# Attention kernel: five PSUM banks for U, a query piece loaded in halves, and row sums spread out again on VectorE

### Which function is being tuned?

```python
def reference(...):                                   # SEQ = D_MODEL = 1024, one layer
    c_act = jax.nn.silu(c)
    mod = c_act @ ada_w[0] + ada_b[0]                 # 1024 x 6144
    sh1, sc1, g1, sh2, sc2, g2 = split(mod, 6)
    h = rms_norm(x) * (1.0 + sc1) + sh1
    x = x + g1 * mlstm_mixer(h, ...)                  # q, k, v, o, gates = h @ w_in; 4 heads
    h = rms_norm(x) * (1.0 + sc2) + sh2
    x = x + g2 * swiglu(h, w_gate_up, w_down)         # D_FF = 2816
    return rms_norm(x) * final_norm_w

def mlstm_mixer(h, w_in, b_if, norm_w, w_out):
    ...
    num = s_inter * (q @ c_prev) + p @ v              # p = exp(decay - max) * (q k^T), causal
    hc = num / max(abs(den), exp(-m_t))
    return (rms_norm(hc) * norm_w * sigmoid(o)) @ w_out
```

### Which lines change?

The U tiles go round five PSUM banks in place of two. The second query piece is loaded in two halves, one ahead of the last `ada_first` piece and one behind it; in the last modulation ScalarE does the 128 columns of the core's own rows first, and the queries then wait for these alone. `row_columns` and `row_maxima` each come one step later among the output gates. Of the 32 additions on VectorE, 12 instead of 15 now stand ahead of the first score, 8 instead of 9 among the slot pairs, 5 instead of 6 among the sums, and 7 instead of 2 beside the low halves of w_out, up to two behind each. The w_out loads move behind later `ada_rest` loads (17, 20 and 23 in place of 13, 15 and 19), and the last two gate pieces go behind the third w_out piece and the first three feed-forward pieces.

```diff
--- before.py
+++ after.py
@@ -81,13 +81,15 @@
 ROWS_STEPS = 16
 
 DVE_BOTH = (1, 3, 5)
-ROWS_AFTER = 4
+ROWS_AFTER = 5
 
 GATES_WITH = {2: (1,), 3: (2,), 4: (3,), 5: (4,), 6: (5,), 7: (6,)}
 Q_WITH = {3: (0, 1), 4: (2,), 5: (3,), 7: (4,)}
 
-ROWS_TURN, ROWS_FIRST = 5, 10
-ROWS_WITH = {0: 2, 1: 3, 4: 4}
+ROWS_TURN, ROWS_FIRST = 5, 7
+ROWS_WITH = {0: 1, 1: 3, 2: 1, 4: 3}
+ROWS_SUMS = {2: 1, 3: 1, 4: 1, 5: 1, 6: 1}
+ROWS_LOWS = (2, 2, 2, 1)
 
 AHEAD = 4
 SLOT_PAIRS = ((0, 1), (2, 3), (4, 5), (6, 7), (8,))
@@ -95,10 +97,11 @@
 FEW = 16 * (2 * NQUAD + 2)
 
 NROWS = NREST + KD
+LOADS_BEHIND = {17: WOUT, 20: WOUT + 1, 23: WOUT + 3}
 
 ROW_BANK = (5, 7)
 COL_BANK = 4
-U_BANK = (6, 7)
+U_BANK = (6, 7, 2, 3, 1)
 SUM_PAIR = (3, 1, 2, 0)
 ROWSUM_BANK = 1
 HEAD_BANK = (6, 7, 2, 3)
@@ -234,7 +237,7 @@
         a0_mm, rows0_ok, mod1_mm, mod1_ok = sem("ada0_mm"), sem("rows0_ok"), sem("mod1_mm"), sem("mod1_ok")
         m_x, slot_ok, small_ok, vn_ok, t_in = sem("modulated"), sem("slot_ok"), sem("small_ok"), sem("vn_ok"), sem("tanh_rows_in")
         border_ok, wgc_ok, b2_mm = sem("border_ok"), sem("wgc_ok"), sem("b2_mm")
-        w_H, w_L = sem("w_H"), sem("w_L")
+        w_H, w_L, wq_in = sem("w_H"), sem("w_L"), sem("wq_half_in")
         q_mm, q_ok, g_mm, o_mm, th_ok = (sem(n) for n in ("q_mm", "q_ok", "gates_mm", "o_mm", "th_ok"))
         g_act, rows_ok, row_mm, a_ok, thr_ok = (sem(n) for n in ("gates_act", "rows_ok", "row_mm", "decay_cols_ok", "thr_ok"))
         u_mm, u_act = sem("u_mm"), sem("u_act")
@@ -383,19 +386,25 @@
                 first(k)
                 if k == 3:
                     load(WQ)
-            load(WQ + 1)
+                if k == KD - 2:
+                    sp.dma_start(raws[WQ + 1][:, 0:PIECE // 2], stream[WQ + 1][:, 0:PIECE // 2]).then_inc(wq_in, 16)
+            sp.dma_start(raws[WQ + 1][:, PIECE // 2:PIECE], stream[WQ + 1][:, PIECE // 2:PIECE]).then_inc(it_in[WQ + 1], 16)
             for i in range(WK, WV):
                 load(i)
             for n in range(NREST):
                 rest(n)
-                if n in (RESTS + 1, RESTS + 3, RESTS + 7):
-                    load(WOUT + (n - RESTS) // 2)
+                if n in LOADS_BEHIND:
+                    load(LOADS_BEHIND[n])
             for i in range(WV, WV + 4):
                 load(i)
-            for j in range(4):
+            for j in range(2):
                 gate_piece(j)
             load(WOUT + 2)
-            for i in range(FF, NITEM):
+            for i in range(FF, FF + 3):
+                load(i)
+            for j in range(2, 4):
+                gate_piece(j)
+            for i in range(FF + 3, NITEM):
                 load(i)
             sp.wait_ge(e_out, 1)
             sp.dma_start(out[:, 0:HALF], x2[:, 0:HALF]).then_inc(out_done, 16)
@@ -503,8 +512,11 @@
                     act.wait_ge(xt_act, NSLOT - len(DVE_BOTH))
                     act.wait_ge(xt_dve, NSLOT + len(DVE_BOTH))
                 act.wait_ge(mod1_ok, k + 1)
-                nc.scalar.activation(xT[:, k, :], xT[:, k, :], ACT.Identity, scale=mod1[:, 2 * k:2 * k + 1],
-                                     bias=mod1[:, 2 * k + 1:2 * k + 2]).then_inc(m_x, 1)
+                for part in ((OWN,), (slice(0, P - BLK), slice(P + BLK, NP))) if k == KD - 1 else ((slice(0, NP),),):
+                    for cols in part:
+                        ins = nc.scalar.activation(xT[:, k, cols], xT[:, k, cols], ACT.Identity, scale=mod1[:, 2 * k:2 * k + 1],
+                                                   bias=mod1[:, 2 * k + 1:2 * k + 2])
+                    ins.then_inc(m_x, 1)
 
 
 
@@ -519,7 +531,7 @@
                                      bias=1.0).then_inc(g_act, 1)
             for d in range(KD):
                 act.wait_ge(u_mm, d + 1)
-                nc.scalar.copy(U[:, d, :], B[U_BANK[d % 2]][:]).then_inc(u_act, 1)
+                nc.scalar.copy(U[:, d, :], B[U_BANK[d % len(U_BANK)]][:]).then_inc(u_act, 1)
             act.wait_ge(row_mm, 1)
             act.wait_ge(a_ok, 1)
             nc.scalar.activation(thr[:], B[7][:, 64 + NDC:64 + NDC + NH], ACT.Exp).then_inc(thr_ok, 1)
@@ -859,13 +871,11 @@
                     dve.wait_ge(th_ok, 2)
                     dve.wait_ge(nw_in, 16)
                     nc.vector.scalar_tensor_tensor(th[:], th[:], 1.0, nwb[:], ALU.add, ALU.mult).then_inc(gate_ok, 1)
-                if d in (2, 4, 6):
-                    add_rests(2)
+                add_rests(ROWS_SUMS.get(d, 0))
                 f_sum(d)
             for i in range(4):
                 low(WOUT + i)
-                if i == 0:
-                    add_rests(2)
+                add_rests(ROWS_LOWS[i])
             assert not rest_left
             dve.wait_ge(den_mm, 1)
             dve.wait_ge(thr_ok, 1)
@@ -1030,7 +1040,7 @@
             def gates(k):
                 if k == 0:
                     pe.wait_ge(wgc_ok, 3)
-                pe.wait_ge(m_x, k + 1)
+                pe.wait_ge(m_x, k + 1 + (k == KD - 1))
                 for j in range(NQUAD):
                     rows_ = slice(QUAD * j, QUAD * (j + 1))
                     start, first, last = P + CHUNK * j, k == 0, k == KD - 1
@@ -1045,7 +1055,9 @@
             def queries(k):
                 if k == 0:
                     pe.wait_ge(b1_ok, 2)
-                if k % 4 == 0:
+                if k == 4:
+                    pe.wait_ge(wq_in, 16)
+                if k in (0, 6):
                     wait_raw(pe, WQ + k // 4)
                 w = raws[WQ + k // 4][:].rearrange("p (k h n) -> p k h n", k=4, h=NH)
                 for h in range(NH):
@@ -1087,11 +1099,11 @@
 
             def u_tile(d):
                 wait_raw(pe, WK + d // 4)
-                if d >= 2:
-                    wait_u(pe, d - 2)
+                if d >= len(U_BANK):
+                    wait_u(pe, d - len(U_BANK))
                 w = raws[WK + d // 4][:].rearrange("p (h n) -> p h n", h=NH)
                 for h in range(NH):
-                    ins = nc.tensor.matmul(as_heads(B[U_BANK[d % 2]][:])[:, :, h, :], w[:, h, d % 4 * P:(d % 4 + 1) * P],
+                    ins = nc.tensor.matmul(as_heads(B[U_BANK[d % len(U_BANK)]][:])[:, :, h, :], w[:, h, d % 4 * P:(d % 4 + 1) * P],
                                            qT[:, h, :].rearrange("p (a b) -> p a b", a=2), start=True, stop=True,
                                            skip_group_check=True)
                 ins.then_inc(u_mm, 1)
```

### What does the profiler show before the change?

How to read it: one execution, slowest core, us unless ns; L and a number is a source line. 1 busy time by engine, 2 the same in 40 slices (tenths; PEclk the granted TensorE clock), 3 DMA queues, 4 the chain that set the end, 5 groups by cost and what they waited for, 6 DMA issues and landing times.

```text
span 306.5 us, 3723 instructions; the slowest of 8 cores (301.2 to 306.5 us)
## 1 busy us (share of the span) xinstructions
PE 274.0 (89%) x1350; PEld 218.2 (71%) x1350; DVE 217.8 (71%) x285; ACT 159.6 (52%) x232; POOL 17.6 (6%) x42
## 2 busy tenths in 40 slices
PE   0767788699999999699999999899999999999990
PEld 0644665594478888588888788688888888888880
DVE  0794111199793799989999658879877798778934
ACT  5794325640191553233047374885675557756723
POOL 8002000200230000001000000000000000000000
PEclk9999999978898888788888888998888888889897
DMA  6999999999999999957569999999999999900001
GB/s 174 313 325 340 329 340 342 337 337 328 318 340 288 326 317 356 336 212 222 223 187 276 309 354 326 323 335 343 318 338 341 343 333 327 314 0 0 3 0 68
DMA packets 15234, 83.83 MB, mean 274 GB/s; under 512 B 2380, under 2 KB 2540, under 8 KB 7408
## 3 DMA queue, kind: packets, MB, share of 16 engines
q1 hardware_dynamic: 13968, 81.68, 80.5%
q0 software_dynamic: 960, 1.63, 2.3%
q10 hardware_dynamic: 288, 0.27, 0.3%
HBM read 83.04 MB, written 0.52 MB: 273 GB/s over the span
## 4 chain that ended last, share of the span: by engine, by line
PE 55%; DMA 18%; DVE 12%; SPq 6%; issue 5%; ACT 2%; DVEq 0%
PE W L996 37%; DMA raw<-stream 10%; DMA rest<-ada_rest 8%; PE W L1159 6%; PE W L1188 6%; SPq L362 4%; PE W L1161 3%; DVE acc L711 2%; DVE xnL L823 2%; SPq L379 2%; PE W L1052 1%; DVE PT L811 1%; PE W L1268 1%; DVE mod L935 1%; DVE PLH L830 1%
## 5 line engine op out<-in xcount | busy, mean ns | idle before, releaser
L683 DVE TENSOR_TENSOR low<-raw,high 128x2048 fp32r<-128x2048 f32 x37 | 83.5, 2288 | 14.4 <-ACT high L477 14.4
L477 ACT CAST high<-raw 128x2048 fp32r<-128x2048 f32 x37 | 69.4, 1915 | 17.6 <-PE W L1161 15.1
L996 PE MATMUL W<-high,h2H 128*128 128x512 f32 x88 | 38.5, 437 | 0.8 <-DVE h2L L950 0.8
L996 PE MATMUL W<-low,h2H 128*128 128x512 f32 x88 | 37.5, 426 | 0.0
L996 PE MATMUL W<-high,h2L 128*128 128x512 f32 x88 | 37.4, 426 | 0.0
L1128 PE MATMUL W<-U,xT 128*128 128x256 f32 (+1 forms) x144 | 37.4, 431 | 0.0
L1128 PEld LDWEIGHTS W<-U,xT 128*128 128x128 f32 x144 | 31.6, 219 | 6.0 <-issue 0.5
L711 DVE SCALAR_TENSOR_TENSOR acc<-rest,cact,acc 128x1024 f32<-128x1024 f32 x22 | 28.1, 1278 | 8.5 <-DMA rest<-ada_rest 6.9
L1159 PE MATMUL W<-PLH,xnH 128*128 128x512 f32 x72 | 29.7, 449 | 2.5 <-DVE PLH L830 2.5
L1007 PE MATMUL W<-ident,xn 128*128 128x128 f32 x72 | 11.5, 316 | 12.8 <-DVE xn L738 12.8
L996 PEld LDWEIGHTS W<-high,h2H 128*128 128x128 f32 x88 | 18.7, 213 | 5.0 <-issue 1.6
(11 more groups left out here) (181 smaller groups left out, 424.3 us busy)
## 6 DMA issues: line engine op xcount, KB each, us to landing
raw<-stream SPq DMA_DIRECT2D x49, 1024.0 KB, 16.2
rest<-ada_rest SPq DMA_DIRECT2D x24, 512.0 KB, 23.1
ada<-ada_first SPq DMA_DIRECT2D x8, 1024.0 KB, 25.4
xn<-x SPq DMA_DIRECT2D x9, 512.0 KB, 10.9
gate<-ada_gates SPq DMA_DIRECT2D x4, 1024.0 KB, 5.1
nwb<-norm_w POOLq DMA_DIRECT2D x1, 512.0 KB, 11.4
x_own<-x POOLq DMA_DIRECT2D x2, 256.0 KB, 4.0
fwb<-final_w POOLq DMA_DIRECT2D x1, 512.0 KB, 11.2
```

The lines of the kernel that those rows point to most:

```text
L477: nc.scalar.copy(highs[i][:], raws[i][:]).then_inc(w_H, 1)
L683: nc.vector.tensor_tensor(lows[i][:], raws[i][:], highs[i][:].bitcast(F32), ALU.subtract).then_inc(w_L, 1)
L996: ins = nc.tensor.matmul(out_ap, lhs[a], rhs[b], start=first and i == 0, stop=last and i == 2, skip_group_check=True)
```

### How long did it take before?

| | |
|---|---|
| time, median of 3 runs | 307.22 us (306.4 to 308.21) |
| the profiled execution | 308.46 us, span 306.5 us on its slowest core |
| spans of the 8 cores | 301.2 to 306.5 us |
| PE busy | 274.0 us (89%) |
| DVE busy | 217.8 us (71%) |
| ACT busy | 159.6 us (52%) |
| moved by DMA | 83.83 MB, mean 274 GB/s |
| the chain that ended last | PE 55%, DMA 18%, DVE 12% of the span |

### What did the forecast say?

It took VectorE to bound the kernel between 75 and 156 us. A 12 us loss behind the sums less 10 us gained ahead, about 2 us slower, less perhaps 1 us from a higher clock, gave 308.3 us, range 303.5 to 312.0.

### What happened to the run time?

Change in run time: +2.9%.

The changed kernel took 316.28 us (median of four runs, 313.74 to 317.44) against 307.44 us for the kernel before on the same chip: a ratio of 1.0288, 95% interval 1.0206 to 1.037, so 8.8 us slower. Some executions are slow, with one half of the cores over 1% longer at a lower granted clock; medians and ratios here are of the others. The span of the slowest core went from 306.5 to 314.2 us.

What follows compares the result with a forecast made beforehand.

Steps and rivals of the forecast that it cites:

- the end of the sums would come 10 us earlier: Weighted sums: with 12 additions ahead, weighting begins near 92.2 instead of 102.50, so the sums end at 146, not 155.8.
- the loss behind the sums would be 12 us: From sums to first transposed head: third gate piece behind four loads, head at t0 + 30.7 instead of t0 + 18.4.
- the query halves would delay the last `ada_first` piece by 1.5 us and be worth nothing: Ahead of the queries: half a load of delay, about 1.5 us; decay rows and VectorE's additions still set this stretch.
- five banks for U would be worth nothing: U stretch: the banks remove TensorE's 2.6 us wait, but decay rows and VectorE's additions set the stretch: worth nothing.
- the pause would give back 1 us through a higher clock: After TensorE's pause: a higher granted clock gives back perhaps 1 us.
- The strongest rival named: Behind the sums: gate pieces land sooner than an in-order queue allows, VectorE carries five more additions (6.5 us), 301 us; faster 0.29.

### Why was the prediction wrong?

The prediction was 308.3 us with a range of 303.5 to 312.0; measured were 316.28 us. It saw both movements, an earlier end of the weighted sums and a longer way from there to the first gated head, and had both sizes off, on the same side. The step that failed most is the first: it took VectorE to bound the kernel until the end of the sums, and TensorE bounded it there.

**The main cause of the slowdown** is the tail: seven additions among the low halves of w_out, of which the last four need the third and the fourth gate piece, and these wait in the load queue behind the third w_out piece and three feed-forward pieces that only the end of the sums releases. VectorE idled 9.5 us for the third piece, TensorE 15.7 us for the first head (core 7). Put alone into the kernel before, on a chip with a faster clock (about 0.95 granted where the first chip granted about 0.88), this tail cost 13.3 us (313.70 against 300.45 us), more than the whole change lost there (5.3 us). Two parts of it were separated at the faster clock, by the mean time from the end of the sums to the first head: 31.7 us in the changed kernel, 24.1 with the two gate pieces ahead of the feed-forward pieces, 19.2 with the additions and gate pieces as before. So about 7.6 us are the place in the queue and 4.9 us the moved additions and their order, which also holds back the third gate piece: with the gate pieces forward it could be issued only 6.8 us behind the sums, when VectorE had freed its buffer. The moved additions are no pure loss, as the sums ended 3.8 us earlier for them (146.6 against 150.4).

**That the end of the sums would come 10 us earlier** was the step that failed most. It came 6.2 us earlier as the mean of the cores (156.0 to 149.9). The prediction held that VectorE bounds the kernel from 75 to 156 us, and let its head start pass to the end unchanged. The head start was 7.8 us at the first weighting (103.1 to 95.3), and 4.8 us at the weights of slots 6 and 7 (128.2 to 123.4), since VectorE now waited for the scores of TensorE: 3.0 us as the mean of the cores (0.95 and 1.90 on core 7), where in the kernel before it waited for none. The trace of the kernel before already showed how full TensorE was: on core 7 it had only 2.5 us of waiting for VectorE in that stretch and 2.6 us for the copies of U, 5.1 us in all, and its scores ran without a gap, 95 matmuls in 24.5 us or 4.1 us for the 16 of one slot. In the changed kernel the 144 score matmuls took 36.6 us, 87.6 to 124.2, and TensorE waited for nothing from there to the end of the sums (core 7).

TensorE's own landmarks, as means of the eight cores, say where the 6.2 us came from. Its first matmul for U came 4.3 us later (57.1 to 61.4), which used up what the stretch of U saved (11.7 to 7.7 us, of which 2.6 us are the wait for the copies). So its first matmul of the sums came only 0.4 us earlier (123.3 to 122.9). The sums themselves took 26.8 us instead of 32.7: 2.6 us by the wait that is gone, and 3.2 us with a higher granted clock, 0.98 over 128 to 151 us on core 7 where before it was 0.82 over 128 to 156 us. On the chip with the faster clock VectorE waited for no score in the changed kernel, and TensorE waited 2.1 us for VectorE; there the same stretch gained 8.4 us.

**That the loss behind the sums would be 12 us** had the mechanism right, a gate piece queued behind four loads that the sums themselves release, and the size short: the mean was 14.8 us (17.0 to 31.8). On core 7 the third gate piece was used 21.1 us behind the end of the sums, where 18.6 had been worked out: the first of the loads took 7.1 us instead of 6.3, and the four behind it 3.5 us each instead of 3.1. With only the third w_out piece ahead of it, the gate piece was used 12.7 us behind the sums. (In that kernel the piece was also held for its buffer, until 6.8 us behind the sums.) On this, the Trainium skill, page "DMA: Bandwidth & Descriptors", section "Queues, rings and completion order", states that each DMA engine takes the descriptors of a ring in ring order; the trace agrees, by 20.7 us behind four loads against 12.7 us behind one, both on chips with the faster clock.

**That the query halves would delay the last `ada_first` piece by 1.5 us and be worth nothing**: the delay was 3.2 us (below) and the query result came 4.4 us later, but at the faster clock it cost nothing that could be measured. With the halves undone the ratio to the kernel before was 1.0182 against 1.0186, and the first weighting came 0.4 us earlier, since VectorE then waited 4.6 us for the loads of its additions (1.91 + 2.71, core 0). The price fell on TensorE at the slower clock: its first matmul for U came 4.3 us later, and from there to the end of the sums it waited for nothing. So the halves may have taken up to about 4 us of the missing gain there; this is an estimate from these rows, and was not tried. The first weighting, too, came at 96.41 on core 7 and not at 92.2 as forecast, with no wait for a load: the last step on the decay rows ahead of it started at 80.05 in place of 73.82.

**That five banks for U would be worth nothing**: at the faster clock, two banks gave 1.0227 (1.0178 to 1.0276) against 1.0186 (1.0126 to 1.0245), which does not tell the two apart, with the sums ending at 145.5 against 146.2 us; the bank wait of 2.6 us only took the place of one for VectorE (2.1 us down to 0.2). At the slower clock it stays open in the same way: TensorE waited for nothing there, so by an estimate up to 2.6 us may have been the banks' doing.

**That the pause would give back 1 us through a higher clock**: from the first gated head to the end of the core's span the mean was 131.2 us before (304.2 less 173.0) and 130.6 after (312.2 less 181.6). That is 0.6 us.

Together: 10 us expected and 6.2 measured, 12 expected and 14.8 measured, 1 expected and 0.6 measured; these three differences are 7.0 us of the 8.0 us by which the forecast was short. The strongest rival named, gate pieces that land sooner than the queue allows, did not occur.

### What carries over to other kernels?

Before work is pushed from one stretch into a later one, ask what the later stretch starts with: here the moved additions needed loads that could be queued only behind others, all released by the same event, and one in-order program of loads turned 6.5 us of additions into 13.3 us of delay. Do not carry the head start of one engine through to the end of a stretch: sum first the waits of the engine that follows. Here they were 5.1 us, and 6.2 us were gained, with a later start of TensorE (4.3 us) against it and a higher clock for it. On the chip with the faster clock TensorE waited 12.4 us in that stretch with the tail alone and 2.1 us in the changed kernel, and 8.4 us were gained. Ask also what delays that engine's own start, as the query halves did. Check the pace of a long unbroken group by its count and total in the timeline (95 matmuls in 24.5 us).

### What did the runs show of the hardware that was not expected?

A load of half size ahead of another delayed it by about as much as a whole one was estimated to (3.1 us). Between VectorE's copies for the last two `ada_first` pieces lie 2.60 us before and 5.21 us after on core 7:

```profile
47.18 0.42 DVE L689 COPY rows<-W 128x256 f32<-128x256 f32 x1 [2.06 <-PE W L1016]
49.78 0.42 DVE L689 COPY rows<-W 128x256 f32<-128x256 f32 x1 [1.26 <-PE W L1016]
```

```profile
48.77 0.42 DVE L701 COPY rows<-W 128x256 f32<-128x256 f32 x1 [1.87 <-PE W L1026]
53.98 0.42 DVE L701 COPY rows<-W 128x256 f32<-128x256 f32 x1 [3.87 <-PE W L1026]
```

The mean over the eight cores went from 2.7 to 5.9 us, 3.2 us more, and 512 KB at 340 GB/s are an estimate of 1.5 us. In the variant with the halves undone the gap was 2.6 us again. Whether the shorter rows of a half (4 KB for each partition) are slower, or the second half, issued right behind, took part of the time, was not tried.

The same changed kernel was bound by different engines on two chips. At a granted clock of 0.88 VectorE waited 3.0 us for the scores and TensorE waited for no weights; at 0.95 VectorE waited for no score and TensorE 2.1 us for the weights (means of the cores, one execution each). The change lost 2.9% on the first chip and 1.9% on the second, with intervals that overlap.
